# Experts evaluated densely: every expert by matmul for every token, instead of gathered rows

## The chip, the cores and the metric

The kernel runs on one core of one Trainium2 chip. The metric is device time in microseconds (us) of that core for one execution, inputs and outputs in the chip's memory.

## The reference

One step of a streaming encoder layer for 1024 prompt tokens and 32 sample tokens, model width 1024, all in float32: gated linear attention, sparse attention, a merge, a layer norm, and then the part that the change touches, PEER, followed by a second layer norm. PEER picks, for each token and each of 8 heads, 16 out of 16384 single-neuron experts, and adds up what these 128 experts give:

```python
v1, i1 = lax.top_k(s1, P_TOPK)                 # 16 of 128 keys, first half
v2, i2 = lax.top_k(s2, P_TOPK)                 # 16 of 128 keys, second half
cand = v1[..., :, None] + v2[..., None, :]     # 256 candidates per head
cidx = i1[..., :, None] * P_NKEYS + i2[..., None, :]
sc, j = lax.top_k(cand, P_TOPK)
e = jnp.take_along_axis(cidx, j, axis=-1)      # expert numbers, 0 to 16383
g = jax.nn.softmax(sc, axis=-1)
a = jax.nn.gelu(jnp.einsum('nhkd,nd->nhk', pu[e], h), approximate=False)
out = jnp.einsum('nhk,nhkd->nd', (g * a), pv[e])
hs = layer_norm(DN_ALPHA * h + out, ln2_g, ln2_b)
```

`pu` and `pv` are tables of 16384 rows of 1024 floats (64 MiB each).

## The kernel before

The kernel is one program in stages: `gated_linear`, `project_attention`, `sparse_attention`, `merge`, and then `run_experts`, which alone the change rewrites. Tokens lie in 9 tiles: eight of 128 prompt tokens, and one of the 32 sample tokens. The merge leaves two copies of its result in the on-chip memory: `h1`, tokens on partitions, and `h1T`, features on partitions. Each engine runs its own list of instructions in order, and they wait for each other on semaphores.

`run_experts` has two kinds of work.

Selection. For a group of tiles (`GROUPS`, here 2, 4 and 3 tiles) TensorE forms the queries for one of 16 half-heads (L1379, 8 matmuls over the group's tokens) and their scores against the 128 keys (L1387), ScalarE copies both out, and VectorE takes the best 16 with `top16` (L1504 to L1511). For each tile `candidates` (L1517 to L1537) forms the 50 sums that can be among the best 16, and picks these. Then for each of the 8 heads three VectorE instructions (L1596, L1600, L1602) turn places into expert numbers, and a softmax gives the weights (L1566 to L1574, the exponential on ScalarE, L1431).

Gathered experts. A tile has 8 turns of 16 rows. For each of the 16, GpSimd issues an indirect transfer that fetches for each of the 128 tokens the row of `pu` of its expert into ring `U` of 8 buffers (L1351), and one for `pv` into ring `V` (L1357). VectorE forms each token's dot product with `h1` (L1614), ScalarE the gelu once per turn (L1471). ScalarE then builds a diagonal matrix of the 128 weights (L1461), and TensorE multiplies it with the fetched rows and adds this up in PSUM (L1412, two matmuls of 512 columns). The V rows run one turn behind the U rows. The sample tile is folded: its 32 tokens take four partitions each, so it needs 2 turns. That makes 66 turns, 1056 fetches of each table. The selection of the later tiles lies between these rows in the same lists (`extras`, `turns`), and some of the tiles are run by a loop of the hardware. At a tile's end `boundary` copies the sum out and runs `layer_norm` (L983 to L995), and SyncE stores the tile (L1307).

## Time and profile before

| | us |
|---|---|
| median of 3 runs | 5072.81 (5067.66 to 5076.1) |
| profiled execution, from its first to its last instruction (span) | 4854.9 |
| median less span | 217.9 |
| TensorE busy | 3808.4 (78%) |
| VectorE busy | 2587.8 (53%) |
| GpSimd busy | 2443.7 (50%) |
| ScalarE busy | 821.8 (17%) |
| bytes moved | 1185 MB, mean 244 GB/s |

No total time is known for the profiled execution itself beyond its span; what lies around the span is taken as the difference to the median. Busy shares are means over stages that differ: up to 1592 us the kernel is in the stages ahead of `run_experts`, where TensorE does most and the memory hardly anything; from about 1690 us to the end the gathers run. A TensorE matmul of float32 has two records in the trace, each with a weight load (PEld), so four records stand for two matmuls. "PEclk" is the granted share of TensorE's full clock.

### The profile page before, as it was taken

How to read it: one execution, taken by the hardware profiler on the slowest of the kernel's cores; microseconds unless marked ns; L12 is line 12 of the kernel's file. 1: busy time of each engine (PE TensorE's matmuls, PEld its weight loads, DVE VectorE, ACT ScalarE, POOL GpSimd, SP SyncE). 2: the span in 40 equal slices, each digit the busy share in tenths (PEclk: the TensorE clock that was granted, in tenths of full speed). 3: DMA queues.
4: the chain of work that ended last, by engine and by line, in shares of the span. 5: the costliest groups of instructions: out<-in, count | busy, mean ns of one | idle time of the engine just before them, and what ended most of it. 6: DMA issues, size and time to landing. Idle time of an engine off the chain costs nothing.

```text
span 4854.9 us, 35025 instructions
## 1 busy us (share of the span) xinstructions
PE 3808.4 (78%) x10196; PEld 1735.7 (36%) x10196; DVE 2587.8 (53%) x5932; ACT 821.8 (17%) x1886; POOL 2443.7 (50%) x2256
## 2 busy tenths in 40 slices
PE   9899898878999667888676667677778667667677
PEld 4444445545664523333222222223234222222222
DVE  0323239997214675666565465465556656445453
ACT  1210123332100111111111111111111111111111
POOL 0000000000000077777777777777777777777776
PEclk9889989987799889999999999999999999999999
DMA  2100100000210499999999999999999999999998
GB/s 82 36 2 2 55 19 20 14 7 1 70 35 27 128 340 347 354 333 332 355 364 363 366 367 360 367 372 362 362 364 388 352 355 355 359 359 353 352 368 320
DMA packets 405562, 1185.00 MB, mean 244 GB/s; under 512 B 39936, under 2 KB 125248, under 8 KB 405264
## 3 DMA queue, kind: packets, MB, share of 16 engines
q0 software_dynamic: 304384, 1107.96, 61.2%
q1 hardware_dynamic: 101008, 74.99, 5.1%
q8 instruction: 81, 1.33, 0.1%
q14 instruction: 89, 0.73, 0.0%
HBM read 1176.60 MB, written 6.20 MB: 244 GB/s over the span
## 4 chain that ended last, share of the span: by engine, by line
POOL 20%; DMA 17%; PE 15%; issue 9%; DVE 5%; ACT 1%; POOLq 0%; DVEq 0%; SPq 0%; ACTq 0%
DMA v_rows<-in_pv,v_rows_at 14%; PE acc L1412 11%; POOL u_rows L1351 10%; POOL v_rows L1357 9%; PE pq_ps L1379 4%; DMA u_rows<-in_pu,u_rows_at 2%; DVE u_rows L1614 1%; PE key_ps L1387 0%; DVE key_at L1507 0%; DVE one_hot L1600 0%; ACT diag L1461 0%; DVE one_hot L1596 0%; DVE key_top L1504 0%; DVE top_at L1507 0%; DVE expert_f L1602 0%
## 5 line engine op out<-in xcount | busy, mean ns | idle before, releaser
L1412 PE MATMUL acc<-v_rows,diag 128*128 128x512 f32 (+1 forms) x4224 | 2064.5, 623 | 840.6 <-DMA v_rows<-in_pv,v_rows_at 587.5
L1614 DVE CUSTOM_DVE_ANT_0 u_rows<-u_rows,late 128x1024 f32<-128x1024 f32 x1056 | 1274.2, 1226 | 1061.5 <-DMA u_rows<-in_pu,u_rows_at 1054.7
L1412 PEld LDWEIGHTS acc<-v_rows,diag 128*128 128x128 f32 (+1 forms) x4224 | 751.2, 192 | 2135.1 <-issue 1261.4
L1357 POOL DMA_INDIRECT v_rows<-in_pv,v_rows_at x1056 | 1225.1, 1160 | 325.3 <-issue 235.8
L1351 POOL DMA_INDIRECT u_rows<-in_pu,u_rows_at x1056 | 1179.8, 1117 | 369.9 <-issue 291.3
L1461 ACT ACTIVATE diag<-ident_sb,expert_w 128x128 f32<-128x128 f32 x1024 | 379.7, 397 | 1451.4 <-PE acc L1412 1364.6
L1338 POOL COPY u_rows_at<-expert 128x16 uint32<-128x16 uint32 (+1 forms) x66 | 20.2, 306 | 1193.2 <-DVE expert L1605 1180.8
L1379 PE MATMUL pq_ps<-xT_sb,w_pq_sb 128*128 128x256 f32 (+2 forms) x768 | 238.8, 465 | 8.2 <-DMA iota_sb<-in_iota 7.6
L306 POOL DMA_DIRECT2D out_gla_p<-gla_S x4 | 2.3, 587 | 480.9 <-DVE gla_S L630 480.9
L1504 DVE MAX8 key_top<-key_scores 128x8 f32<-128x128 f32 (+1 forms) x288 | 68.1, 283 | 271.2 <-ACT key_scores L1447 171.3
L930 DVE MAX8 m<-score 128x8 f32<-128x384 f32 (+6 forms) x209 | 183.4, 878 | 5.3
L744 PE MATMUL att_pg<-xT_sb,w_b 128*128 128x352 f32 x384 | 155.7, 571 | 34.9 <-DVE mT L968 34.9
L1379 PEld LDWEIGHTS pq_ps<-xT_sb,w_pq_sb 128*128 128x128 f32 x768 | 147.0, 193 | 97.2 <-issue 77.7
L932 DVE MATCH_REPLACE8 score<-m,score 128x384 f32<-128x384 f32 (+6 forms) x209 | 179.9, 861 | 0.0
L335 PE MATMUL gla_pp<-xT_sb,w_gk 128*128 128x352 f32 x384 | 163.3, 538 | 3.9 <-ACT late L458 3.6
L155 PE MATMUL zps<-w_dsa,xT_sb 128*128 128x512 f32 (+3 forms) x432 | 142.8, 491 | 8.4 <-DMA w_dsa<-in_w_in 8.4
L630 DVE SCALAR_TENSOR_TENSOR gla_S<-gla_S,dec,gla_pu 128x128 f32<-128x128 f32 x128 | 44.5, 348 | 171.7 <-PE gla_pu L403 168.3
L1075 PE MATMUL mg_pm<-w_out_sb,mT 128*128 128x512 f32 (+1 forms) x288 | 125.0, 593 | 1.7 <-DVE mT L1114 1.7
L744 PEld LDWEIGHTS att_pg<-xT_sb,w_b 128*128 128x128 f32 x384 | 90.4, 242 | 100.2 <-issue 76.6
L1054 PE MATMUL mg_pm<-xT_sb,w_merge 128*128 128x352 f32 x384 | 119.5, 465 | 5.6 <-DMA w_merge<-in_w_pa 5.6
L761 PE MATMUL att_ps<-kT,aqT 64*128 64x512 f32 (+3 forms) x192 | 98.0, 627 | 19.8 <-DVE mx L955 18.1
L1440 ACT COPY pqT<-pq_ps 128x256 f32<-128x256 f32 (+2 forms) x48 | 21.7, 452 | 525.0 <-PE pq_ps L1379 525.0
(207 smaller groups left out, 3045.9 us busy)
## 6 DMA issues: line engine op xcount, KB each, us to landing
w_pq_sb<-in_w_pq SPq DMA_DIRECT2D x48, 512.0 KB, 12.6
u_rows<-in_pu,u_rows_at POOLq DMA_INDIRECT x1056, 6.2
v_rows<-in_pv,v_rows_at POOLq DMA_INDIRECT x1056, 6.2
xT_sb<-in_xT SPq DMA_DIRECT2D x8, 528.0 KB, 7.0
w_gvr<-in_w_in SPq DMA_DIRECT2D x2, 2048.0 KB, 13.0
w_gk<-in_w_in SPq DMA_DIRECT2D x8, 512.0 KB, 6.1
w_dsa<-in_w_in SPq DMA_DIRECT2D x2, 2048.0 KB, 10.3
w_b<-in_w_in SPq DMA_DIRECT2D x8, 512.0 KB, 4.2
```

The source lines that it names most:

```text
L155: last = pe.matmul(zps[0:ROWS[t], t % 2, c * 512:c * 512 + b - a], xT[:, k, tok(t)], w[:, k, a:b], start=(k == 0), stop=(k == KD - 1))
L335: last = pe.matmul(pp[:, c, 0:b - a], wk[:, h % 2, part, kk, :], xT[:, kk, a:b], start=(kk == 0), stop=(kk == KD - 1))
L744: last = pe.matmul(pg[:, 0:b - a], wb[:, f % 2, lo + kk, :], rhs[:, kk, a:b], start=(kk == 0), stop=(kk == kn - 1))
L930: link.add(dve.max(m8[0:R, r % 2, :], s))
L932: link.add(dve.match_replace(s, m8[0:R, r % 2, :], s, GONE))
L1075: last = pe.matmul(pm[0:R, 2 * (t % 2) + c, :], mT[:, kk, tok(t)], wo[:, kk, c * 512:(c + 1) * 512], start=(kk == 0), stop=(kk == KD - 1))
L1351: pool.indirect_dma_start(out=U[:, j % RING, :], out_offset=None, in_=io["pu"], in_offset=bass.IndirectOffsetOnAxis(ap=atu[:, b, j:j + 1], ...
L1357: pool.indirect_dma_start(out=V[:, j % RING, :], out_offset=None, in_=io["pv"], in_offset=bass.IndirectOffsetOnAxis(ap=atv[:, b, j:j + 1], ...
L1379: last = pe.matmul(pq[:, i % 2, 0:e - a], wq[:, i % 2, kk, :], h1T[:, kk, a:e], start=(kk == 0), stop=(kk == KD - 1))
L1412: last = pe.matmul(acc[0:R, c * 512:(c + 1) * 512], dg[:, j % DG, 0:R], V[:, j % RING, c * 512:(c + 1) * 512], start=False, stop=False)
L1461: act.activation(dg[:, j % DG, 0:ROWS[tile]], src, ACT.Copy, scale=wt[:, 1 - b, j:j + 1]).then_inc(diag_done, 1)
L1614: dve.tensor_tensor_reduce(U[:, j % RING, :], U[:, j % RING, :], h1[:, t, :], 1.0, 0.0, ALU.mult, ALU.add, dots[:, b, j:j + 1]).then_inc(d ...
```

## The change

`run_experts` no longer gathers. It evaluates all 16384 experts for every token by matmul, and multiplies with a matrix of gates that is zero for the experts that a token hasn't picked.

- The experts lie in 128 blocks of 128 (`NBLK`). The tokens are in three groups of 2, 3 and 4 tiles, 256, 384 and 416 tokens, and each group goes over all 128 blocks. For a block TensorE multiplies the turned block of `pu` with `h1T` (8 matmuls over the group's tokens, into `up`), ScalarE takes the gelu, VectorE multiplies with the block's gates in `gring`.
- Four blocks (`SB`) make a superblock. A *unit* is one tile and one half of the width: 4 matmuls of 512 columns, one for each block of the superblock, weights from `gring` with a step of 4 floats, moving data the rows of `pv`. VectorE adds the unit's PSUM to `h1` (`add`). The units of a superblock run during the blocks of the next one (`allot`): 1, 1 or 2 and 2 in each block in the three groups. The last ones come behind the last block ("rest").
- `pu` has to lie with features on partitions. In the first group TensorE turns each block (`turn_block`, 8 transposes one block ahead), ScalarE copies it, and SyncE also writes it to memory (`utd`), from where groups two and three read it.
- The gates: selection is as before up to expert numbers and softmax. Then the tile's 128 choices are transposed ("turn"), and for each token VectorE makes two 128x128 one-hot matrices (`two` from the expert number modulo 128, `one` from its quotient, times the weight) and TensorE multiplies them to a 128x128 matrix, the token's gates for all experts ("gate", 4 tokens in a step). ScalarE copies them to `stage`, and GpSimd writes 16 tokens at a time to memory (`gd`). SyncE reads the part of a group and a superblock back in pieces of 256 bytes.
- The selection of the first group stands ahead of all blocks. That of the next group is spread behind the first 114 blocks of the current one, in shares given by `cost` (`beside`), and the norms of the group before stand behind its blocks 6, 8, and so on. All engines follow the one order of `program()`.
- All loops are written out.

```diff
--- before.py
+++ after.py
...
-    GROUPS = [[0, 1], [2, 3, 4, 5], [6, 7, 8]]
+    GROUPS = [[0, 1], [2, 3, 4], [5, 6, 7, 8]]
+    NBLK = NKEYS
+    SB = 4
+    NS = NBLK // SB
+    VR = 2 * SB
+    UR = 3
+    GR = 3
+    SUB = 16
+    QT = 4
...
+    UNITS = [[(t, c) for t in GROUPS[g] for c in range(2)] for g in range(NG)]
...
+    def allot(S, q):
+
+        n = len(UNITS[S // NS])
+        return range(n * q // SB, n * (q + 1) // SB)
...
+    def unit_bank(S, i):
+
+        n = units_through(S) - len(UNITS[S // NS]) + i
+        first = units_through(NS - 1)
+        if n < first:
+            return n % 2, n - 2
+        m = n - first
+        return m % 4, n - 4 if m >= 4 else first - 2 + m if m < 2 else -1
...
+    def select_steps(g):
+        out = [("query", g, b) for b in range(NB + 1)]
+        for t in GROUPS[g]:
+            out.append(("cand", t))
+            out += [("pick", t, h) for h in range(PH)]
+            out += [("soft", t), ("turn", t)]
+            out += [("gate", t, u) for u in range(ROWS[t] // QT)]
+        return out
+
+    def cost(s):
+        return {"query": 1.4 * len(GROUPS[s[1]]) if s[0] == "query" else 0, "cand": 14.0, "pick": 2.7, "soft": 3.0, "turn": 0.5, "gate": 1.5}[s[0]]
+
+    def beside(g):
+
+        out = [[] for _ in range(NBLK)]
+        if g + 1 < NG:
+            steps = select_steps(g + 1)
+            total = sum(cost(s) for s in steps)
+            at = 0.0
+            for s in steps:
+                out[int(at / total * (NBLK - 14))].append(s)
+                at += cost(s)
+        if g:
+            for i, t in enumerate(GROUPS[g - 1]):
+                out[SB + 2 + 2 * i].append(("norm", t))
+        return out
+
+    def program():
+
+        for s in select_steps(0):
+            yield s
+        yield ("first",)
+        for g in range(NG):
+            side = beside(g)
+            for b in range(NBLK):
+                yield ("block", g, b)
+                for s in side[b]:
+                    yield s
+        yield ("rest",)
+        for t in GROUPS[-1]:
+            yield ("norm", t)
+
+    fill, units, subtile = {}, {}, {}
+    for g in range(NG):
...
+        un = sb("u_nat", [P, 2, D])
+        ut = sb("u_turned", [P, UR, KD, P])
+        gring = sb("gate_ring", [P, GR, MAXN, SB])
+        gl = sb("gelu", [P, 2, MAXN])
+        vr = sb("v_rows", [P, VR, D])
...
+        up = ctx.enter_context(nc.psum_tensor("u_ps", [P, 2, 512], F32))
+        vp = ctx.enter_context(nc.psum_tensor("v_ps", [P, 4, 512], F32))
+        sp_ = ctx.enter_context(nc.psum_tensor("side_ps", [P, 2, 512], F32))
...
+        utd = nc.dram_tensor("u_turned_d", [NBLK, P, D], F32, kind="Internal").ap()
+        gd = nc.dram_tensor("gates_d", [NT // SUB, P, NS, SUB * SB], F32, kind="Internal").ap()
...
+                def load_nat(b):
+                    if b >= 2:
+                        sp.wait_ge(t_ready, 2 * (b - 1))
+                    sp.dma_start(un[:, b % 2, :], puv[b]).then_inc(un_in[b % 2], 16)
...
+                def load_rows(n):
+                    if n >= VR:
+                        sp.wait_ge(unit_ready, units_through((n - VR) // SB))
+                    sp.dma_start(vr[:, n % VR, :], pvv[n % NBLK]).then_inc(v_in[n % VR], 16)
...
+                    sp.dma_start(gring[:, S % GR, 0:(e - a) * SUB, :].rearrange("p (s t) i -> p s (t i)", t=SUB),
+                                 gd[a:e, :, s, :].rearrange("s p x -> p s x")).then_inc(g_in[S % GR], 16)
...
+                stored = 0
+                for s in program():
+                    if s[0] == "first":
+                        load_gates(0)
+                        load_gates(1)
+                    elif s[0] == "block":
+                        _, g, b = s
+                        n = g * NBLK + b
+                        S, q = divmod(n, SB)
+                        if q == 0 and S >= 1:
+                            if S + 1 < NG * NS:
+                                load_gates(S + 1)
+                            if S >= 2:
+                                for x in range(SB):
+                                    load_rows(S * SB + x)
+                        if g == 0:
+                            if b + 2 < NBLK:
+                                load_nat(b + 2)
+                            sp.wait_ge(t_copied, 2 * (b + 1))
+                            sp.dma_start(utd[b], ut[:, b % UR, :, :].rearrange("p k e -> p (k e)")).then_inc(ut_out[b % UR], 16)
+                        if NBLK <= n + 2 < MAIN:
+                            load_turned(n + 2)
+                        if (g, b) == (1, 0):
+                            sp.wait_ge(t_ready, 2 * NBLK)
+                            sp.dma_start(gain, io["ln2_g"].to_broadcast([P, D])).then_inc(ln_in, 16)
+                            sp.dma_start(offset, io["ln2_b"].to_broadcast([P, D])).then_inc(ln_in, 16)
+                        if g and b >= NBLK // 2 and stored < GROUPS[g][0]:
...
-                            pool.indirect_dma_start(out=U[:, j % RING, :], out_offset=None, in_=io["pu"],
-                                                    in_offset=bass.IndirectOffsetOnAxis(ap=atu[:, b, j:j + 1], axis=0)).then_inc(u_in[j % RING], 16)
...
+                def turn_block(b):
+                    pe.wait_ge(un_in[b % 2], 16 * (b // 2 + 1))
+                    for half in range(2):
+                        if b:
+                            pe.wait_ge(t_copied, 2 * (b - 1) + half + 1)
+                        for kk in range(4 * half, 4 * half + 4):
+                            last = pe.transpose(vp[:, 2 + half, (kk % 4) * P:(kk % 4 + 1) * P], un[:, b % 2, kk * P:(kk + 1) * P], ident[:])
+                        last.then_inc(t_ready, 1)
...
+                        last = pe.matmul(vp[0:R, bank, :], gring[:, S % GR, x:x + R, q], vr[:, (S * SB + q) % VR, c * 512:(c + 1) * 512],
+                                         start=(q == 0), stop=(q == SB - 1))
...
-                            last = pe.matmul(acc[0:R, c * 512:(c + 1) * 512], dg[:, j % DG, 0:R], V[:, j % RING, c * 512:(c + 1) * 512],
-                                             start=False, stop=False)
...
+                        if g == 0 and b + 1 < NBLK:
+                            turn_block(b + 1)
+                        if g == 0:
+                            pe.wait_ge(t_copied, 2 * (b + 1))
+                        else:
+                            loads = sum(1 for m in range(NBLK, n + 1) if m % UR == n % UR)
+                            pe.wait_ge(ut_in[n % UR], 16 * loads)
+                        if n >= 2:
+                            pe.wait_ge(u_used, n - 1)
...
+                            last = pe.matmul(up[:, n % 2, 0:e - a], ut[:, n % UR, kk, :], h1T[:, kk, a:e], start=(kk == 0), stop=(kk == KD - 1))
...
+                        for k in range(QT):
+                            last = pe.matmul(sp_[:, m % 2, k * P:(k + 1) * P], two[:, n % 2, k, :], one[:, n % 2, k, :], start=True, stop=True)
...
+                        act.activation(gl[:, n % 2, 0:e - a], up[:, n % 2, 0:e - a], ACT.Gelu).then_inc(u_used, 1)
...
-                        dve.tensor_tensor_reduce(U[:, j % RING, :], U[:, j % RING, :], h1[:, t, :], 1.0, 0.0, ALU.mult, ALU.add,
-                                                 dots[:, b, j:j + 1]).then_inc(dot_done, 1)
...
+                def gate(t, u):
+                    n = units[t, u]
+                    if u == 0:
+                        dve.wait_ge(side_copied, fill["tr", t] + 1)
+                    if n >= 2:
+                        pt, pu_ = (t, u - 2) if u >= 2 else (t - 1, ROWS[t - 1] // QT + u - 2)
+                        dve.wait_ge(side_ready, fill["gt", pt, pu_] + 1)
+                    for k in range(QT):
+                        x = u * QT + k
+                        dve.tensor_scalar(two[:, n % 2, k, :], line[:], chosenT[:, 1, x:x + 1], None, ALU.is_equal)
+                        last = dve.tensor_scalar(one[:, n % 2, k, :], line[:], chosenT[:, 0, x:x + 1], chosenT[:, 2, x:x + 1], ALU.is_equal, ALU.mult)
...
+                        w = gring[:, S % GR, 0:e - a, q]
+                        dve.tensor_tensor(w, w, gl[:, n % 2, 0:e - a], ALU.mult).then_inc(w_ready, 1)
+                        if S:
+                            for i in allot(S - 1, q):
+                                add(S - 1, i)
```

## Rows read from the trace of the kernel before

**Rows 1.** The page: busy time, share and instructions of each engine; slices; queues; memory.
```profile
span 4854.9 us, 35025 instructions
PE 3808.4 (78%) x10196; PEld 1735.7 (36%) x10196; DVE 2587.8 (53%) x5932; ACT 821.8 (17%) x1886; POOL 2443.7 (50%) x2256
...
q0 software_dynamic: 304384, 1107.96, 61.2%
```

**Rows 2.** Windows: stretch, length, busy time of engines, PEclk, DMA share, GB/s.
```profile
1440.00:1560.00 120.00, 118.33 (x324) 57.15 (x324) 45.09 (x67) 9.03 (x16) 0.00 (x0) 1.00 0.09 28
...
1592.00:1690.00 98.00, 67.96 (x324) 58.60 (x324) 59.24 (x354) 16.32 (x36) 3.66 (x5) 0.85 0.43 125
...
2350.00:4832.00 2482.00, 1779.60 (x3809) 671.69 (x3809) 1363.74 (x2901) 379.54 (x992) 1944.78 (x1797) 0.97 0.97 363
```

**Rows 3.** Waits from 1733 us on: who waited for whom: us, times, longest.
```profile
DVE u_rows L1614 <- DMA u_rows<-in_pu,u_rows_at: 1050.0, 652, 4.7
...
PE acc L1412 <- DMA v_rows<-in_pv,v_rows_at: 587.5, 586, 3.7
```

**Rows 4.** Chain in order of time: start, length, eight matmuls of 512 columns.
```profile
1806.75 6.87 PE pq_ps L1379 x16
```

**Rows 5.** Timeline, matmuls of 352 columns: start, length, instructions.
```profile
1423.26 4.90 PE L1054 MATMUL mg_pm<-xT_sb,w_merge 128*128 128x352 f32 x16
...
1430.36 4.90 PE L1054 MATMUL mg_pm<-xT_sb,w_merge 128*128 128x352 f32 x16
```

**Rows 6.** Timeline, first selection: matmuls of 128 and of 256 columns.
```profile
1612.74 0.61 PE L1387 MATMUL key_ps<-pk_sb,pqT 128*128 128x128 f32 x4
...
1613.18 3.62 PE L1379 MATMUL pq_ps<-xT_sb,w_pq_sb 128*128 128x256 f32 x16
...
1616.64 0.61 PE L1387 MATMUL key_ps<-pk_sb,pqT 128*128 128x128 f32 x4
```

**Rows 7.** Timeline, eight transposes.
```profile
1583.53 1.09 PE L1066 MATMUL mg_pm<-ident_sb,late 128*128 128x128 f32 x8
```

**Rows 8.** Timeline of VectorE: last top-16 of the queries; candidates done; first pick.
```profile
1668.33 0.29 DVE L1507 FIND_INDEX8 key_at<-key_top,key_scores 128x8 uint32<-128x128 f32 x1
...
1681.57 0.23 DVE L1537 CAST top_at_f<-top_at 128x128 f32<-128x128 uint32 x1
1681.83 0.99 DVE L1596 TENSOR_TENSOR one_hot<-iota_sb,top_at_f 128x800 f32<-128x800 f32 x1
...
1684.91 0.17 DVE L1605 CAST expert<-expert_f 128x16 uint32<-128x16 f32 x1
```

**Rows 9.** Timeline, first softmax.
```profile
1727.99 0.16 DVE L1566 COPY total<-top 128x8 f32<-128x8 f32 x1
...
1729.41 0.29 DVE L1574 TENSOR_TENSOR weight<-top,total 128x128 f32<-128x128 f32 x1
```

**Rows 10.** Timeline, a 128x128 VectorE operation and the next one behind it.
```profile
1592.28 0.16 DVE L1488 TENSOR_SCALAR alpha_ident<-ident_sb 128x128 f32<-128x128 f32 x1
1592.40 0.09 DVE L1489 MEMSET fold<- 128x32 f32 x1
```

**Rows 11.** Groups by form from 1580 us on: count, busy us, mean ns.
```profile
L1634 DVE COPY y<-acc 128x1024 f32<-128x1024 f32 x8 | 9.8, 1223 | 10.8 <-PE acc L1419 10.8
...
L1521 DVE TENSOR_SCALAR key_at_f<-key_at_f 128x128 f32<-128x128 f32 x8 | 1.8, 227 | 0.3
...
L1440 ACT COPY pqT<-pq_ps 128x512 f32<-128x512 f32 x16 | 9.4, 586 | 251.5 <-PE pq_ps L1379 251.5
```

**Rows 12.** Transfers: timeline of a 2 MiB load and its reader; issues with KB and landing.
```profile
522.08 4.23 SPq L114 DMA_DIRECT2D w_dsa<-in_w_in  x3
...
529.87 8.70 PE L155 MATMUL zps<-w_dsa,xT_sb 128*128 128x512 f32 x13 [8.36 <-DMA w_dsa<-in_w_in]
...
w_b<-in_w_in SPq DMA_DIRECT2D x8, 512.0 KB, 4.2
...
x_tok<-in_x_p SPq DMA_DIRECT2D x8, 512.0 KB, 3.6
```

**Rows 13.** Timeline of the last tile's norm and store.
```profile
4847.08 1.27 DVE L983 BATCH_NORM_STATS2 ln_st<-y 32x6 f32<-32x512 f32 x2
...
4852.53 0.33 SPq L1307 DMA_DIRECT2D out_y_s<-y  x1
```

689 lines of the change are left out of this document (334 added, 355 removed).

## Prediction

> **What bounds the kernel now.** I read the page first, then windows by stage, then waits. The page puts TensorE at 78% of the span and everything else near half [rows 1]. The windows split that: where the gathers run, the DMA engines are busy 0.97 of the time at 363 GB/s, while TensorE has 1780 of 2482 us, VectorE 1364 and GpSimd 1945 [rows 2]. The waits say which ends last: VectorE waits 1050 us for rows of `pu`, TensorE 588 us for rows of `pv` [rows 3]. So the stretch from 1733 us to the end is bound by memory traffic. The gathers' queue moves 1108 MB [rows 1], and no engine but the DMA is full. A dense evaluation has far fewer bytes and far more multiplications, so what matters is TensorE's price for a matmul.
>
> **The prices of a matmul.** Eight matmuls of 512 columns take 6.87 us, 0.859 each [rows 4]. Twelve of 352 lie between two starts 7.10 us apart, 0.592 each [rows 5]. Eight of 256 take 1616.64 - 1613.18 = 3.46 us, 0.433 each, and two of 128 take 0.44 us, 0.22 each [rows 6]. Price goes by columns, and a dense stretch runs at clock 1.00 (the 2.4 GHz level) with 118.3 of 120 us busy [rows 2]. The line from 352 to 512 gives 0.645 for 384 columns and 0.699 for 416. Eight transposes take 1.09 us [rows 7].
>
> **What stays.** All up to the first candidates, done at 1681.8 us of the span [rows 8]. Loads of the first query weights move from SyncE's queue to GpSimd's, and 5 MiB of `pu` and `pv` are issued beside them; a query step there takes 3.9 us and has two buffers, so I cost this at nothing (at most 10 us, if one load is late).
>
> **What goes.** Everything of 1685 to 4855 us that isn't selection: 2112 indirect transfers, their dot products, diagonals and 2112 matmuls of 512 columns, all of it on or beside the path that ends.
>
> **Selection of the first group, now alone.** Before, its picks lay beside the first gathers. For tile 0: 8 picks at 3.05 us (1681.83 to 1685.08 with the cast that goes, 3.25) [rows 8] are 24.4. The softmax took 1.7 us [rows 9], and with three integer steps, a copy and the exponential's table change it is about 4. Transposing the choices is 1.5. Then 32 gate steps of 8 VectorE operations 128x128. Such an operation is 0.16 us long but the next begins after 0.12 [rows 10]; a strided one is 0.227 [rows 11]. I take 0.14, 1.1 us a step (TensorE's four matmuls are 0.9), so 35 us. That makes 66. Tile 1 has the candidates too, 1668.6 to 1681.8 = 13.1 [rows 8], so 79. The blocks start at 1681.8 + 66 + 79 = 1827, plus 3 for the first turned block and what isn't hidden of the gates' way out and back: 1830.
>
> **The blocks, TensorE alone.** Dots: 1024 matmuls in each group, 443 + 660 + 716 = 1819 us. Units: 32 superblocks x 18 tile halves x 4 = 2304 matmuls x 0.859 = 1979. Transposes: 128 x 1.09 = 140. Sum 3938 us. By group a block is 1.09 + 3.46 + 3.44 = 7.99, then 5.16 + 5.15 = 10.31, then 5.59 + 6.87 = 12.46 us, and x 128 that is 1023, 1320 and 1595.
>
> Does something else set the block? ScalarE has a gelu and two copies of 0.59 us [rows 11], VectorE a product of at most 0.7 and one or two adds of 0.65 (half of the 1.22 us for 1024 elements from PSUM [rows 11]). Selection adds to VectorE some 320 us in group one and 370 in group two, 2.5 and 2.9 a block. It stays below half. The product of block n has all of block n+1 to finish, and only a superblock's first unit needs it at once. So TensorE is the bound, and the rest costs through waits inside a block.
>
> **Selection beside blocks.** Queries for 3 tiles: 16 x (8 x 0.645 + 3 x 0.22) = 93 us of TensorE; for 4 tiles 16 x (8 x 0.699 + 4 x 0.22) = 104.
>
> Gates are the added wait. TensorE's gate matmuls wait for VectorE's one-hots. VectorE makes them only after the adds of the same block, which wait for TensorE's units, and behind TensorE's waiting matmul stands its whole next block. So a block with k gate steps costs TensorE 0.65 (add) + 0.2 (two handovers) + 1.1 k + 0.9 (the last step's own matmuls). The shares in `cost` put 333 units of weight for group two over 114 blocks, 2.92 each, and the 96 gate steps of 1.5 on some 49 blocks, k = 1.95: 49 x 3.9 = 191 us. For group three it is 408 units, 3.58 each, 104 steps on 44 blocks, k = 2.4: 44 x 4.36 = 192. The softmax and the transposed choices make TensorE wait as well, 5 us a tile, 15 and 20. Candidates hold VectorE for 13 us, of which blocks of 8 to 10 us absorb most: 3 a tile, 9 and 12.
>
> **The queue of group one.** At a superblock's first block SyncE waits for the last unit of the superblock before last, and then issues in this order: gates (0.5 MiB in 256-byte pieces), four blocks of `pv` (2 MiB), and only then the block of `pu` that TensorE turns at the start of the very next block. A 2 MiB load lands 7.8 us after issue, 512 KB in 3.6, so 1.4 for each further 512 KB; pieces of 512 bytes instead of 4 KB add 0.6 [rows 12], and for 256 I take 1.3. The late block lands after 3.6 + 5 x 1.4 + 1.3 = 11.9 us, and TensorE is there after 8.0. That is a stall of 3.9 us where nothing else lengthens the block. Gate and query blocks do (about 12 us). Some 40 blocks with picks and the last 14 don't, 13 superblocks: 50 us. In groups two and three the turned block is wanted two blocks later, over 20 us, so nothing.
>
> The Trainium skill's page "DMA: Bandwidth & Descriptors" (section Specifications) asks for at least 512 bytes a piece for full rate. If the gates' pieces cost double, the late block lands 1.4 us later and the sum grows by 18 us. No 256-byte load of this size is in the trace.
>
> **The sum.** Group one 1023 + 93 + 191 + 15 + 9 + 50 = 1381, group two 1320 + 104 + 192 + 20 + 12 = 1648, group three 1595: 4624. The end has four norms in a row, 5.45 us each from first to store [rows 13], and a store, 25; before, only one such norm stood there. Span 1830 + 4624 + 25 = 6479 us. Around it I leave 218 us, the median less the span before, which no row explains. That gives 6697, say 6700 us, 32% slower. Bytes fall to about 610 MB (three times `pv`, four passes over `pu`, gates out and back), some 130 GB/s, but that resource is no longer the one that ends last.
>
> **Bounds of the unknown costs.** One-hots at 0.12 us lie inside TensorE's 0.9; with the adds hidden too, and no stall, the sum falls by 230 to 6470. Never below nothing: each unknown is a wait or an operation that is added. Above: at 0.227 us an operation a step is 1.8, and 264 steps x 0.7 = 185, so 6885. If the late block of `pu` stalls every superblock of group one by 12 us, 384 - 50 = 334, so 7030.
>
> **The rivals.** (a) *One-hot steps are slow*, as above, 6885. For it: the only 128x128 operation with two numbers in its row that comes in numbers took 0.227 us, and ScalarE's copy of gates writes in pieces of four floats. Against: that one was strided, the one-hots are not. (b) *Traffic of group one*, 7030. For it: one queue, loads issued late, and a write of 512 KB for each block beside. Against: 1.9 MB a block at 8 to 12 us is 160 to 240 GB/s, below the 363 that the gathers reached. (c) *Weight loads of the units*. They read `gring` with a step of four floats; none in the trace does so. A load of 128 weights has a spacing of 0.11 us when packed (four in 0.44 [rows 6]), and the matmul record beside it 0.43, so it may become 3.9 times dearer before it shows. At five times it is 0.55, and 4608 records x 0.12 = 553 us: 7250. The Trainium skill's page "Advanced Engine Details and Errata" (section SBUF Cachelines) says that reads which meet a new 16-byte line each time are penalised, and a step of four floats is that; it gives no factor. No row bears on it. (d) *Not slower after all.* The place is the price of a float32 matmul. The blocks have 4855 - 1830 - 25 = 3000 us before the change breaks even; after 686 us of selection and waits that leaves 2314 for work that costs 3938 by the rows, so a matmul of 512 columns would have to take 0.50 us instead of 0.859. At half the price the kernel ends at 6700 - 1969 = 4730 us. Three rows of other widths and the dense window say it doesn't. That the change doesn't do what it says would need gathers to remain; none does.
>
> **How the numbers follow.** Chances: 0.57 for the forecast (6570 to 6830), 0.08 for less (waits hidden, to 6450), 0.15 for (a), 0.12 for (b), 0.06 for (c), 0.02 for (d). The range 6450 to 7100 leaves out (c), (d) and the far end of (b). About 0.2% is what a measurement of this kernel can tell from no change; all cases but (d) lie far above it, so slower has 0.98, and the rest is shared.
>
> **What would show it.** After: TensorE busy over 85% of the span, the blocks starting near 1830 us; blocks of 8.0, 10.3 and 12.5 us where nothing is beside; units at 0.43 us a record; TensorE idle by 2 us before gate matmuls, put down to VectorE's one-hots, and by 4 us before transposes, put down to loads of `pu`, every fourth block; DMA share below a half; no wait on transfers in groups two and three. It is wrong if record times differ from 0.43 us, if weight loads end last, or if group three is longer than 1.6 ms.

## The result, and the profile after

The changed kernel takes 6820.84 us (median, 6811.45 to 6827.22) against 5070.24 us (5054.55 to 5076.1) before: a ratio of 1.345, 95% interval 1.341 to 1.349. It is 34.5% slower. The forecast was 6700 us with a range of 6450 to 7100.

The sign and the range held. But the median is nearer to 6700 than the argument deserves: two errors of opposite sign nearly cancelled, as the stages show.

The page of the kernel after: span, busy time of TensorE and VectorE, granted clock by fortieths of the span, memory traffic.

```profile
span 6809.6 us, 53234 instructions
PE 6146.8 (90%) x19815; PEld 3981.6 (58%) x19815; DVE 2480.7 (36%) x6822; ACT 884.4 (13%) x1666; POOL 82.8 (1%) x127
...
PEclk8799888699799989898999989899999999999999
...
HBM read 541.16 MB, written 142.52 MB: 100 GB/s over the span
```

TensorE is busy for 90% of the span (78% before [rows 1]), memory traffic has fallen from 244 to 100 GB/s (687 MB moved, where the forecast had about 610), and no engine but TensorE is near its limit. That is the picture the prediction drew. The digits of PEclk are what it did not draw: 8s stand among the 9s in group one and the first half of group two, while group three is 9 throughout.

Windows of the kernel after: selection of the first group, then group one, two and three (columns as in [rows 2]: length, busy time of TensorE, its weight loads, VectorE, ScalarE, GpSimd, then PEclk, DMA share, GB/s).

```profile
1592.00:1892.00 300.00, 153.81 (x862) 127.94 (x861) 238.54 (x1014) 53.10 (x103) 22.59 (x32) 0.82 0.28 102
1892.00:3405.00 1513.00, 1306.05 (x5196) 1047.65 (x5196) 506.80 (x1758) 270.88 (x526) 29.32 (x43) 0.91 0.49 166
3405.00:5159.00 1754.00, 1616.46 (x4798) 1076.57 (x4797) 667.90 (x2151) 160.41 (x302) 26.26 (x40) 0.95 0.34 112
5159.00:6785.00 1626.00, 1625.32 (x4144) 941.21 (x4142) 313.09 (x415) 75.77 (x138) 0.00 (x0) 1.00 0.30 100
```

Here TensorE's idle time of a group is its length less its busy time: 207 us in group one, 138 in group two, under 1 in group three. The waits name it (us in total, times, longest):

```profile
PE side_ps L1496 <- DVE hots L1678: 324.3, 215, 2.6
...
PE v_ps L1415 <- DMA u_nat<-in_pu: 59.5, 15, 5.4
...
PE side_ps L1472 <- DMA w_pq_sb<-in_w_pq: 19.8, 9, 9.4
```

L1496 are the gates' matmuls, L1678 the one-hot with the weight; 43 us of their waits lie ahead of the blocks, 144 in group one, 137 in group two. L1415 are the transposes of a block of `pu`. These are the two waits that the prediction named, with 281 us in the two groups where its terms leave 203, and 59.5 where it had 50.

The blocks themselves. The timeline at the end of group one has two blocks with nothing beside, and group three is uniform (start, length; the record of a last matmul runs over its successor's start, so intervals are read between starts):

```profile
3386.65 3.61 PE L1434 MATMUL v_ps<-v_rows,gate_ring 128*128 128x512 f32 x8
3390.10 1.04 PE L1415 MATMUL v_ps<-ident_sb,u_nat 128*128 128x128 f32 x8
3390.97 3.62 PE L1456 MATMUL u_ps<-xT_sb,u_turned 128*128 128x256 f32 x16
3394.43 3.61 PE L1434 MATMUL v_ps<-v_rows,gate_ring 128*128 128x512 f32 x8
...
6009.64 7.03 PE L1434 MATMUL v_ps<-v_rows,gate_ring 128*128 128x512 f32 x16
6016.51 5.75 PE L1456 MATMUL u_ps<-xT_sb,u_turned 128*128 128x416 f32 x16
6022.10 7.03 PE L1434 MATMUL v_ps<-v_rows,gate_ring 128*128 128x512 f32 x16
```

A block is 7.78 us in group one (3386.65 to 3394.43; forecast 7.99) and 12.46 in group three (6009.64 to 6022.10; forecast 12.46). In group three half the blocks take that and the others 12.56 or 12.70, which makes its 10 us over the forecast. The prices of a matmul were right within 1%. What is over in group one are the transposes: eight take 0.87 us from start to start (3390.10 to 3390.97), where the forecast took the record's length, 1.09.

And a block with gates, in group two:

```profile
4368.79 3.60 PE L1434 MATMUL v_ps<-v_rows,gate_ring 128*128 128x512 f32 x8
4374.98 1.16 PE L1496 MATMUL side_ps<-hots 128*128 128x128 f32 x8 [2.59 <-DVE hots L1678]
4376.79 1.78 PE L1496 MATMUL side_ps<-hots 128*128 128x128 f32 x8 [0.65 <-DVE hots L1678]
4378.35 6.42 PE L1456 MATMUL u_ps<-xT_sb,u_turned 128*128 128x384 f32 x16
```

The wait in brackets is the forecast one. What follows is not: the second step's eight matmul records last 1.78 us where the first's last 1.16, and the sixteen of the dots take 6.42 us where the same sixteen take 5.32 in blocks without gates. TensorE runs at the lower of its two levels (1.2 instead of 2.4 GHz) for a part of what follows such waits. The same stands behind a late block of `pu`:

```profile
2178.47 1.54 PE L1415 MATMUL v_ps<-ident_sb,u_nat 128*128 128x128 f32 x8 [3.46 <-DMA u_nat<-in_pu]
2179.80 4.90 PE L1456 MATMUL u_ps<-xT_sb,u_turned 128*128 128x256 f32 x16
2184.53 3.61 PE L1434 MATMUL v_ps<-v_rows,gate_ring 128*128 128x512 f32 x8
...
3030.86 1.09 PE L1415 MATMUL v_ps<-ident_sb,u_nat 128*128 128x128 f32 x8 [3.92 <-DMA u_nat<-in_pu]
3031.80 3.62 PE L1456 MATMUL u_ps<-xT_sb,u_turned 128*128 128x256 f32 x16
3035.25 3.61 PE L1434 MATMUL v_ps<-v_rows,gate_ring 128*128 128x512 f32 x8
```

The 3.46 us are the forecast stall (3.9). Behind it eight transposes take 1.33 us instead of 0.87 and the dots 4.73 instead of 3.46: another 1.7 us. At 3342.94, behind a wait of 4.44 us, the eight take 1.76 us from start to start, twice 0.87, which is the lower level throughout. Thirteen of the 15 waits for a late block last 3.46 to 5.39 us. Slow work of this kind follows twelve of them, but not the one of 3.92 us at 3030.86, behind which the dots take 3.45 us. So the length of a wait alone does not tell what it costs.

By stage, forecast and measured (the forecast with each group's last units in the group after it, where the trace has them):

| stage | forecast us | measured us | difference |
|---|---|---|---|
| up to the blocks | 1830 | 1892 | +62 |
| group one, busy / idle | 1188 / 179 | 1306 / 207 | +118 / +28 |
| group two, busy / idle | 1511 / 130 | 1616 / 138 | +105 / +8 |
| group three | 1616 | 1626 | +10 |
| end | 25 | 25 | 0 |
| span | 6479 | 6810 | +331 |
| around the span | 218 | 2 | -216 |
| time | 6697 | 6811 | +114 |

The profiled execution took 6811.45 us for a span of 6809.6. Nothing lies around it.

### The profile page after: what moved, and what is told of

It reads as the page before. It is cut to its first block, busy times and chain, and to the rows that moved or that the text cites. A ratio compares the mean times of both kernels' runs of the same rounds, so it can differ in the third digit from the quotient of the medians.

```text
span 6809.6 us, 53234 instructions
## 1 busy us (share of the span) xinstructions
PE 6146.8 (90%) x19815; PEld 3981.6 (58%) x19815; DVE 2480.7 (36%) x6822; ACT 884.4 (13%) x1666; POOL 82.8 (1%) x127
## 4 chain that ended last, share of the span: by engine, by line
PE 64%; DVE 8%; DMA 3%; SPq 1%; issue 0%; ACT 0%; DVEq 0%; POOLq 0%
PE v_ps L1434 28%; PE u_ps L1456 27%; PE side_ps L1496 4%; DVE hots L1678 3%; PE side_ps L1472 3%; DVE hots L1677 3%; PE v_ps L1415 2%; DMA u_nat<-in_pu 2%; DVE late L1693 1%; DMA w_pq_sb<-in_w_pq 1%; SPq L1313 1%; PE side_ps L1479 0%; DVE hots L1638 0%; DVE hots L1641 0%; DVE expert_f L1643 0%
## 5 line engine op out<-in xcount | busy, mean ns | idle before, releaser
L1434 PE MATMUL v_ps<-v_rows,gate_ring 128*128 128x512 f32 (+1 forms) x4608 | 2043.4, 593 | 0.0
L1456 PE MATMUL u_ps<-xT_sb,u_turned 128*128 128x256 f32 (+2 forms) x6144 | 1940.9, 470 | 0.0
L1434 PEld LDWEIGHTS v_ps<-v_rows,gate_ring 128*128 128x128 f32 (+1 forms) x4608 | 1320.2, 290 | 602.9 <-issue 167.0
L1456 PEld LDWEIGHTS u_ps<-xT_sb,u_turned 128*128 128x128 f32 x6144 | 1191.1, 197 | 676.9 <-issue 375.3
L1715 DVE TENSOR_TENSOR gate_ring<-gate_ring,gelu 128x256 f32<-128x256 f32 (+2 forms) x384 | 310.3, 808 | 1894.7 <-ACT gelu L1521 1876.3
L1693 DVE TENSOR_TENSOR late<-late,v_ps 128x512 f32<-128x512 f32 (+1 forms) x558 | 382.9, 686 | 1268.7 <-PE v_ps L1434 1268.6
L1496 PE MATMUL side_ps<-hots 128*128 128x128 f32 x2112 | 413.2, 361 | 325.3 <-DVE hots L1678 324.3
L1496 PEld LDWEIGHTS side_ps<-hots 128*128 128x128 f32 x2112 | 358.9, 257 | 420.1 <-DVE hots L1678 418.9
L1678 DVE TENSOR_SCALAR hots<-line,chosen_t 128x128 f32<-128x128 f32 x1056 | 360.7, 342 | 0.0
L1677 DVE TENSOR_SCALAR hots<-line,chosen_t 128x128 f32<-128x128 f32 x1056 | 296.5, 281 | 7.5 <-ACT chosen_t L1552 3.6
L1472 PE MATMUL side_ps<-xT_sb,w_pq_sb 128*128 128x256 f32 (+2 forms) x768 | 239.3, 466 | 20.6 <-DMA w_pq_sb<-in_w_pq 19.8
L1415 PE MATMUL v_ps<-ident_sb,u_nat 128*128 128x128 f32 x1024 | 166.2, 316 | 59.9 <-DMA u_nat<-in_pu 59.5
L1415 PEld LDWEIGHTS v_ps<-ident_sb,u_nat 128*128 128x128 f32 x1024 | 147.5, 167 | 88.3 <-DMA u_nat<-in_pu 70.0
```

The lines of the kernel that those rows point to most:

```text
L1415: last = pe.transpose(vp[:, 2 + half, (kk % 4) * P:(kk % 4 + 1) * P], un[:, b % 2, kk * P:(kk + 1) * P], ident[:])
L1434: last = pe.matmul(vp[0:R, bank, :], gring[:, S % GR, x:x + R, q], vr[:, (S * SB + q) % VR, c * 512:(c + 1) * 512], start=(q == 0), stop=( ...
L1456: last = pe.matmul(up[:, n % 2, 0:e - a], ut[:, n % UR, kk, :], h1T[:, kk, a:e], start=(kk == 0), stop=(kk == KD - 1))
L1472: last = pe.matmul(sp_[:, m % 2, 0:e - a], wq[:, i % 2, kk, :], h1T[:, kk, a:e], start=(kk == 0), stop=(kk == KD - 1))
L1496: last = pe.matmul(sp_[:, m % 2, k * P:(k + 1) * P], two[:, n % 2, k, :], one[:, n % 2, k, :], start=True, stop=True)
L1677: dve.tensor_scalar(two[:, n % 2, k, :], line[:], chosenT[:, 1, x:x + 1], None, ALU.is_equal)
```

## The experiments

The question was where +331 and -216 come from, and whether the waits carry more than their own length. The theory (A in most runs): a wait of TensorE costs itself and then clock. Rivals: strided weight loads, traffic, or work of another kind slowed TensorE in groups one and two. The first four runs and the kernel before beside them ran on one chip, as did the next four, and the last three. Between such sets the kernel before differs by up to 1.2% (5012, 5031 and 5048 us, and 5070 in the set of the result), and the kernel after has a set of its own. So differences of that size are read from the stages in the traces. Group three takes 1625 or 1626 us in the kernel after and in the float32 runs of two other sets that leave it alone, so TensorE's stages can be compared across them.

**One-hots ahead of the adds.** VectorE makes a block's one-hots before it waits for the block's units, where all the side steps of the block are gates.

```diff
                         dve.tensor_tensor(w, w, gl[:, n % 2, 0:e - a], ALU.mult).then_inc(w_ready, 1)
+                        m = at_ + 1
+                        while m < len(order) and order[m][0] not in ("block", "rest"):
+                            m += 1
+                        if all(x[0] == "gate" for x in order[at_ + 1:m]):
+                            for x in range(at_ + 1, m):
+                                gate(order[x][1], order[x][2])
+                                skip.add(x)
                         if S:
```

> All against the changed kernel (median 6821 us, span 6810). In every block whose side steps are gate steps alone, VectorE makes the one-hots before the adds of that block instead of behind them, so that they are made while TensorE runs the units. The work is the same. Theory A: TensorE's waits for one-hots (281 us in groups one and two, 2.6 us at most each) are what pulls the granted clock from 1.00 in group three down to 0.91 and 0.95, so both go together: waits below 100 us, clock at 0.96 or more in groups one and two, 300 to 400 us less, span 6410 to 6510. Theory B: the clock falls because the 128-column matmuls and transposes are short, whatever the waits: the clock stays at 0.91 and 0.95 and only the waits go, 180 to 250 us less, span 6560 to 6630.

6475.59 us (6473.81 to 6477.36). Windows of groups one and two:

```profile
1901.00:3244.00 1343.00, 1226.75 (x5201) 980.40 (x5200) 502.26 (x1757) 267.25 (x526) 29.32 (x43) 0.96 0.55 187
3244.00:4825.00 1581.00, 1538.78 (x4799) 1021.29 (x4798) 662.94 (x2151) 160.42 (x302) 26.27 (x40) 0.99 0.37 125
```

The two groups are 343 us shorter. The waits for one-hots in them fell by 212 us (281 to 69), those for `u_nat` rose by 27 (60 to 87, the shorter blocks meet the same late load), and TensorE's busy time for the same instructions fell by 157 (1306 to 1227, 1616 to 1539), with PEclk up from 0.91 and 0.95 to 0.96 and 0.99. So beside 212 us of waits, 157 us of busy time came back, most of it as clock. The forecast had 203 us for the waits, and nothing for the 157, which are the largest piece of +331. They came from an order in VectorE's list and are no property of the dense evaluation.

**The late block first.** SyncE issues the load of `pu` ahead of the gates and rows of `pv` at a superblock's first block.

```diff
+                        if g == 0 and b + 2 < NBLK:
+                            load_nat(b + 2)
                         if q == 0 and S >= 1:
...
                         if g == 0:
-                            if b + 2 < NBLK:
-                                load_nat(b + 2)
```

> Group one only: at a superblock's first block SyncE issues the block of the first table that is turned next ahead of the gates and the four blocks of the second table, instead of behind them. Order of the queue is the cause: TensorE's 60 us of waits for that block (15 times, up to 5.4 us) vanish and the clock in group one rises a little: 60 to 110 us less, span 6700 to 6750. Traffic as such is the cause: the waits go over to the blocks behind it in the queue, less than 20 us change.

6732.6 us (6716.95 to 6733.35). The waits for `u_nat` fell from 59.5 us to 2.1, and group one went from 1513 to 1426:

```profile
1905.00:3331.00 1426.00, 1277.39 (x5193) 1026.95 (x5192) 506.40 (x1757) 268.78 (x526) 29.32 (x43) 0.93 0.52 176
```

57 us of wait went, and 29 of busy time with it (1306 to 1277).

**A wait in every block of group three.** TensorE waits for the product of its own block before it goes on to the units, a wait of 1.5 us in each of the 128 blocks.

```diff
                         last.then_inc(u_ready, 1)
+                        if g == NG - 1:
+                            pe.wait_ge(w_ready, n + 1)
```

> Group three has no work beside its blocks, runs at clock 1.00 and is busy for 1625 of 1626 us. Here TensorE waits in each of its 128 blocks, between dots and units, for the gelu and the product of that same block: 0.52 + 0.92 us and three handovers, about 1.85 us, 237 us in all. Theory A (waits of 2 us lower the clock as well): the clock of group three falls to 0.93 to 0.97, and the span grows by 290 to 360 us, to 7100 to 7170. Theory B (they don't): the clock stays at 0.99 or more, the span grows by 220 to 250 us, to 7030 to 7060.

7063.63 us (7057.09 to 7070.16). It lies between the two expected ranges. The wait, group three, and two blocks of it:

```profile
PE v_ps L1434 <- DVE gate_ring L1717: 198.5, 128, 1.6
...
5179.00:7043.00 1864.00, 1665.48 (x4144) 934.17 (x4143) 308.82 (x414) 75.83 (x138) 0.00 (x0) 1.00 0.26 87
...
6000.07 7.26 PE L1434 MATMUL v_ps<-v_rows,gate_ring 128*128 128x512 f32 x16 [1.53 <-DVE gate_ring L1717]
6007.16 5.75 PE L1456 MATMUL u_ps<-xT_sb,u_turned 128*128 128x416 f32 x16
6014.44 7.26 PE L1434 MATMUL v_ps<-v_rows,gate_ring 128*128 128x512 f32 x16 [1.53 <-DVE gate_ring L1717]
```

The group is 238 us longer for 198.5 us of waits. A block takes 14.37 us instead of 12.46: 1.53 of idle, 0.16 because the matmuls ahead of the wait show their whole length (5.75 us instead of the 5.59 from start to start), and 0.22 in the units behind it (7.09 us from start to start instead of 6.87). PEclk stays at 1.00. So the simple form of the theory, that each wait costs clock, is false: one wait of 1.5 us between 13 us of dense work costs none. Strings of small matmuls with a wait before each cost clock, and so did twelve of the thirteen long waits for a late block.

The run also gives a measure of what isn't clock: busy time rose by 40 us (1625 to 1665) for 128 waits at a clock of 1.00, some 0.3 us a wait.

**Packed weights for the units.** They read their weights from consecutive places instead of with a step of four floats (other numbers, so the output is not the layer's).

```diff
-                        last = pe.matmul(vp[0:R, bank, :], gring[:, S % GR, x:x + R, q], ...
+                        last = pe.matmul(vp[0:R, bank, :], gring[:, S % GR].rearrange("p t i -> p (t i)")[:, 4 * x + q * R:4 * x + q * R + R], ...
```

> The units' weights are read as packed columns from the same buffer instead of with a step of four floats. That gives each matmul the gates of other tokens and experts, so what comes out isn't the layer's result; instructions, waits and sizes are the same. The weight loads fall from 309 to 190 ns. Hidden behind 427 ns of matmul records, they cost nothing today: time within 0.2%, span 6800 to 6820. If part of them shows: 20 us less or more than that.

6795.11 us (6785.23 to 6811.1), with the groups at 1502, 1751 and 1626 us: no difference that counts. The median lies 0.4% below that of the kernel after, in another set; the profiled execution took 6811.1 us against 6811.45. The weight loads of the kernel after and of this one (count, busy us, mean ns):

```profile
L1434 PEld LDWEIGHTS v_ps<-v_rows,gate_ring 128*128 128x128 f32 x4096 | 1253.4, 309 | 452.2 <-issue 16.3
...
L1434 PEld LDWEIGHTS v_ps<-v_rows,gate_ring 128*128 128x128 f32 x4096 | 778.2, 190 | 884.3 <-issue 843.9
```

The stride makes a load 1.6 times as long, and 309 ns still lie beside a matmul record of 430. The Trainium skill's page "Advanced Engine Details and Errata" (section SBUF Cachelines) says that a new 16-byte line at each access is penalised; the trace agrees, and has the size that the page leaves open. Rival (c) had the mechanism right: weights with a step load more slowly. By its own sum nothing would show below a factor of 3.9, and the factor is 1.6.

**The kernel before, traced again.** Unchanged.

> The kernel before, unchanged, for a second trace of it. Question: where are the 218 us that lie between the span of the first trace (4854.9) and the median of its timed runs? Theory A: nothing lies around the span; the span of an execution ends some 2 us below its time, and the first trace was itself of a shorter execution. Then the time and the span agree within 3 us, near 5010 to 5060 both, and the added 150 to 200 us lie in the gather stretch (1733 us to the end), as a lower rate than 363 GB/s at the same 0.97 share of the DMA engines. Rival B (the sum's): the span is again 4850 to 4860, and 160 to 220 us of the time lie outside it.

Time 5025.88 us, span 5023.7. The page's execution had a span of 4854.9. Windows of the first trace and of the second, from 1690 us to near the end:

```profile
1690.00:4832.00 3142.00, 2288.99 (x4997) 888.54 (x4998) 1782.15 (x4107) 478.08 (x1248) 2435.25 (x2240) 0.96 0.97 359
...
1690.00:5000.00 3310.00, 2335.23 (x4995) 909.75 (x4996) 1797.61 (x4212) 477.65 (x1248) 2445.45 (x2243) 0.93 0.92 340
```

Theory A holds for what lies around a span: 2 us here, and 2.1 to 2.2 in each of the 21 timed executions of this kernel in the three sets. From the first indirect load of `pu` to the last it is 3122 us in the first trace and 3270 in the second, with 359 and 340 GB/s in the windows above. So the first trace is of a shorter execution than any of the timed ones (5003 us is the shortest on record). Its own time isn't on record; with 2 us around the span it would be 4857 us, an estimate. Why it was shorter stays open. In the second trace TensorE has 147 us of waits that are put down to its own issue, which the first has not.

**Work added into the waits.** Before each gate step TensorE multiplies 512 columns that nobody reads, into the bank that the step then overwrites.

```diff
-                        pe.wait_ge(hots_ready, n + 1)
                         free(m)
+                        pe.matmul(sp_[:, m % 2, 0:512], ident[:], h1T[:, 0, 0:512], start=True, stop=True)
+                        pe.wait_ge(hots_ready, n + 1)
```

> The kernel after with work added: ahead of each gate step, TensorE multiplies 512 columns (0.86 us) into the bank that the step overwrites anyway, while it would wait for the one-hots. All orders stay. Theory A (the missing 220 us of groups one and two are granted clock lost to the waits of strings of gates): the filler lies in the waits, waits for the one-hots fall from 324 to under 120 us, the clock of the two groups rises from 0.91 and 0.95 to 0.95 or more, and the time falls though 200 steps x 0.86 us of work come in: 6600 to 6720. Rival B (the slower TensorE there has another cause, such as the shape of the matmuls or the stores beside): clock and time stay, 6800 to 6850, or the time rises where the filler sticks out.

6697.11 us (6682.14 to 6703.94): 1.8% less than the kernel after, with more work. Groups one and two, and a string of gates:

```profile
1886.00:3330.00 1444.00, 1291.37 (x5390) 988.68 (x5390) 507.02 (x1758) 265.63 (x526) 29.38 (x43) 0.98 0.51 174
3330.00:5029.00 1699.00, 1620.07 (x5004) 1045.01 (x5003) 666.68 (x2150) 160.66 (x302) 26.33 (x40) 1.00 0.34 116
...
4368.94 1.16 PE L1497 MATMUL side_ps<-hots 128*128 128x128 f32 x8 [1.73 <-DVE hots L1679]
4369.93 1.02 PE L1494 MATMUL side_ps<-xT_sb,ident_sb 128*128 128x512 f32 x2
...
4373.55 5.33 PE L1456 MATMUL u_ps<-xT_sb,u_turned 128*128 128x384 f32 x16
```

The clock is 0.98 and 1.00, and the dots behind the string take 5.33 us again (6.42 above). The two groups hold 200 such multiplications, 200 x 0.86 = 172 us. Less these, busy time is 1291 - 83 = 1208 and 1620 - 89 = 1531, against 1306 and 1616: 183 us came back although order, data and semaphores are the same. The waits for one-hots fell by 114 (281 to 167), since the filler lies in them, and 172 - 183 - 114 = -125 is the change of the two groups (3267 to 3143). One number missed: the waits were to fall below 120 us in all and are 169, since ahead of the first step of a block 1.7 of 2.6 us remain. This is the run that shows clock lost by idle time as a cause of its own: no work was removed. The filler also puts wide matmuls among the small ones, but in the first run, which left the small matmuls as they were, the clock came back as well.

**All three reorderings.** As the first two, and the first rows of `pv` are loaded behind the first turned choices instead of at the start.

> Both reorderings together (VectorE makes the one-hots ahead of the adds in blocks whose side steps are all gates; SyncE issues the late block of pu first at a superblock), and the rows of pv are loaded after the first turned choices instead of at the start of the selection. All float32, the same values. Theory A (each removed wait costs itself and the clock behind it, and they are independent): from 6475.6 the 87 us of waits for u_nat go with some 20 us of clock, and of 17 us of waits for w_pq before the blocks 15 go: 6350 (6330 to 6375). Rival B (the two gains share the same lost clock, and each has taken all of it alone): only the waits that are left go, less than 87 in all, 6390 to 6430.

6329.69 us (6325.38 to 6340.5), at the lower end of theory A's 6330 to 6375. Groups one and two:

```profile
1883.00:3095.00 1212.00, 1179.75 (x5197) 948.33 (x5196) 501.75 (x1757) 264.32 (x526) 29.32 (x43) 1.00 0.60 207
3095.00:4672.00 1577.00, 1534.43 (x4796) 1018.73 (x4795) 662.74 (x2150) 160.41 (x302) 26.26 (x40) 1.00 0.37 125
```

At a clock of 1.00 TensorE is busy for 1180 and 1534 us, and in group three for 1626 as everywhere. The forecast's busy terms were 1188, 1511 and 1616. So its count of work was right, and the rest was idle time and clock. One part missed: the waits for query weights stayed (19.0 us in all, 19.8 in the kernel after), so the rows of `pv` loaded beside them were not their cause.

**Query weights by SyncE again.** For the first group only, as before the change.

```diff
+                    if s[0] == "query" and s[1] == 0 and s[2] + 2 < NB:
+                        load_query(s[2] + 2)
...
-                load(0, 0)
-                load(0, 1)
```

> The kernel after with the first group's 16 loads of query weights issued by SyncE again, as before the change; GpSimd keeps those of groups two and three. Leaving the loads of pv out of the way did nothing to these waits (19.0 us against 19.8), so the 5 MiB beside them are not their cause. Theory A (the move to GpSimd's queue is: each issue there takes 0.88 us, 1.79 for the first two, and the step goes from 3.9 to 4.3 us): the waits of 17 us before the blocks fall below 5, the steps go back to 3.9 to 4.0 us, and the blocks start 12 to 20 us sooner after the last merge; the time falls by 10 to 20 us, 6800 to 6812. Rival B (the copy of the scores, or their buffers, set the step): the step stays 4.3, the waits move to another name, and the time stays.

6805.06 us (6785.58 to 6829.46), not to be told from the kernel after. Waits ahead of the blocks, and two steps of its queries:

```profile
PE side_ps L1482 <- DMA iota_sb<-in_iota: 9.7, 1, 9.7
PE side_ps L1482 <- DMA w_pq_sb<-in_w_pq: 6.1, 3, 5.5
...
1638.80 3.69 PE L1482 MATMUL side_ps<-xT_sb,w_pq_sb 128*128 128x256 f32 x16
1642.33 0.61 PE L1489 MATMUL side_ps<-pk_sb,pqT 128*128 128x128 f32 x4
1643.05 3.69 PE L1482 MATMUL side_ps<-xT_sb,w_pq_sb 128*128 128x256 f32 x16
```

The weights' waits fell from 17.4 to 6.1 us, and a wait for the constants behind them in the same queue took the place of the first. From the last merge step to the first block it is 289.9 us in both kernels. Theory A fell: the queue was not what made queries slow. A step is 4.24 us here and 3.90 before (1645.14 to 1649.04 in that trace), because the next query starts 0.72 us after the scores do instead of 0.44. By the code, queries and scores now share two side buffers, and each waits until the one before last is copied; that this is the cause was not tried by itself.

**Units and dots in bfloat16.** They read the upper halves of the same float32 values, so operands are truncated; bytes, loops and waits stay. Once alone, once on top of the three reorderings.

```diff
+        ut16 = ut[:].rearrange("p u k e -> p (u k e)").bitcast(BF)
...
+        def top_half(view, start, count, step=1):
+            first = 2 * start + 1
+            return view[:, first:first + 2 * step * (count - 1) + 1:2 * step]
...
-                            last = pe.matmul(up[:, n % 2, 0:e - a], ut[:, n % UR, kk, :], h1T[:, kk, a:e], start=(kk == 0), stop=(kk == KD - 1))
+                            last = pe.matmul(up[:, n % 2, 0:e - a], top_half(ut16, ((n % UR) * KD + kk) * P, P), top_half(h16, kk * NT + a, e - a), start=(kk == 0), stop=(kk == KD - 1))
```

> The kernel after with units and dots reading the upper two bytes of the same float32 values as bfloat16 (operands truncated, so less precise); no reordering. The records of the run with everything showed 0.23 us for 512 columns. Theory A (with TensorE's work down to a quarter, its waits for one-hots and for the late block of pu are still on the path, as VectorE's chains and the loads now set the block): 4550 to 4800, that is 130 to 380 above the 4418 of the run with the reorderings. Rival B (once TensorE is fast its waits no longer matter, another resource ends last anyway): 4400 to 4460.

> As the run with both reorderings, but units and dots read the upper two bytes of the same float32 values as bfloat16 (step of two), so their operands are truncated and the result is less precise; bytes moved, loops and waits stay. It asks for the step on which the sign hung: the price of a float32 matmul. Theory A (price by columns, four passes for float32, one for bfloat16, the step of two free): a 512-column matmul costs 0.21 to 0.22 us instead of 0.86, TensorE has about 2.8, 3.4 and 4 us of work a block, and another resource bounds each group: VectorE's selection in groups one and two, the traffic everywhere (251, 196 and 163 MB at most at 363 GB/s are 692, 541 and 448 us). Total 3900 to 4400 us, below the kernel before. Rival B (the step of two makes a read twice as dear): 0.43 us for 512 columns, TensorE bound again, 4300 to 4700. Rival C (weight loads of 128x128 bind at 0.2 to 0.3 us each): records 0.3 us apart, near 4500.

Alone 4557.9 us (4548.91 to 4560.3), a ratio of 0.9015 (0.8967 to 0.9063) to the kernel before in the same set. With the reorderings 4417.75 us (4413.31 to 4426.0), 0.8817 (0.8797 to 0.8837), 18 us above the expected range. Timeline, then TensorE's waits, of the latter:

```profile
3628.99 1.99 PE L1444 MATMUL v_ps<-v_rows,gate_ring 128*128 128x512 bf16 x8
3630.82 1.52 PE L1466 MATMUL u_ps<-xT_sb,u_turned 128*128 128x384 bf16 x8
...
PE side_ps L1506 <- DVE hots L1688: 296.0, 240, 3.8
PE u_ps L1466 <- DMA u_turned<-u_turned_d: 271.1, 45, 8.4
```

Eight matmuls of 512 columns take 1.83 us, 0.229 each against 0.859 in float32: 3.75 times less. Rival B's 0.43 us, a read made twice as dear by the step of two, did not come; what the step costs was not tried by itself. TensorE is then no longer the bound: groups one to three take 887, 910 and 699 us, their DMA shares are 0.84, 0.64 and 0.69, and next to the one-hots stands a wait that the kernel after does not have, 271 us for the stored transposes of `pu`. This settles the step that the sign rested on. The dense evaluation lost to the gathers by the price of a float32 matmul, as rival (d) put it. At about a quarter of that price, and with less precise operands, it beats them by 10%, and by 12% with the reorderings. The reorderings are worth 140 us here (4558 to 4418, two sets), less than their 491 in float32 (6821 to 6330, two sets); that the waits for loads take their place is argued, not tried.

**The best of these with the queries by SyncE.**

> The run with everything in bfloat16 and SyncE issuing the first group's query weights. Theory A: 10 to 20 us from the start of the blocks, and nothing else: 4400 (4395 to 4410). Rival B: SyncE has its loads of pv behind those of the query weights now, and what that takes away is lost again at the first superblocks: 4418.

4413.85 us (4394.36 to 4426.39), 0.8723 (0.8670 to 0.8776) to the kernel before in its set. It can't be told from 4418, as rival B has it and as the same edit did in float32; but the four executions spread over 32 us, so theory A's gain of 10 to 20 us is not excluded by the time alone.

## Why the prediction was right, and where it was not

**Prices of a matmul: right.** Blocks of 7.78 and 12.46 us against 7.99 and 12.46, and busy times at full clock within 1.6% of the terms in each group (run with all reorderings). The term of the transposes was 0.22 us a block too large, 28 us in all. That the change is slower followed from these prices alone: without any wait in the blocks the sum is 1830 + 1188 + 1511 + 1616 + 25 = 6170 us, 22% above the kernel before. One of the prediction's signs of being wrong came up narrowly, group three longer than 1.6 ms: it is 1626 us, or 1605 without group two's last units. Its blocks are within 2% of 12.46 us and no weight load ends last, so this tells little against the prices.

**Start of the blocks, 1830: 62 us short.** The term of a gate step was mis-sized. It took 0.14 us for an operation of VectorE from an operation without a number per partition [rows 10], and noted the row of 0.227 [rows 11] as a rival. That row's operation was misread: by the code it has one number, the same for all partitions, and not two. The pair of one-hots takes 0.45 us, a step 1.81:

```profile
L1678 DVE TENSOR_SCALAR hots<-line,chosen_t 128x128 f32<-128x128 f32 x384 | 131.1, 341 | 0.0
L1677 DVE TENSOR_SCALAR hots<-line,chosen_t 128x128 f32<-128x128 f32 x384 | 107.7, 281 | 0.5 <-ACT chosen_t L1552 0.3
...
1851.24 1.16 PE L1496 MATMUL side_ps<-hots 128*128 128x128 f32 x8 [0.65 <-DVE hots L1678]
1853.06 1.16 PE L1496 MATMUL side_ps<-hots 128*128 128x128 f32 x8 [0.66 <-DVE hots L1678]
```

64 steps x 0.7 = 45 us, just rival (a)'s price. It came out by luck: the one-hots are 0.28 and 0.34 us long and overlap, and only half of the pair's 0.45 equals that row. Another 11 us are queries, costed at nothing: 16 steps, from the first to the last 73.3 us against 62.0, whose steps are longer with either queue; where the load comes from makes no difference to the start of the blocks (289.9 us in both kernels). Some 12 are that the merge ended later in this execution, and the rest of the selection was a few shorter.

**Waits for one-hots: the place and the cause right, the size in two errors.** Idle time for gates was to be 105 and 98 us (the terms 191 and 192 less the gates' own matmuls) and is 144 and 137. Of the waits of softmax and candidates, 56 us in all, the two groups show none; why was not tried. Sum 259 forecast, 281 measured, so the two errors nearly cancel.

**The late block of `pu`: right**, 50 us forecast in 13 superblocks, 59.5 in 15 waits, and gone when the order of the queue is changed. No transfer was late in groups two and three. The stalls are 9.5 us over the term: thirteen are 4.4 us in the mean where 3.9 was forecast, and two short ones (2.43 and 0.30 us) come to them. The Trainium skill's page "DMA: Bandwidth & Descriptors" (section Specifications) asks for 512 bytes a piece, and at double price for the gates' 256-byte pieces it would have been 18 us, an estimate. The trace doesn't show that price: in group one the gates' loads of 512 KB land 4.5 us after issue in the median, where the sum had 4.9 (3.6 + 1.3).

**The clock: missing.** 223 of the 331 us are busy time beyond the forecast's in groups one and two. The text read the granted clock of 1.00 from a dense window [rows 2], used its prices for all blocks, and counted each new wait at its own length. A row of the same group stood beside it with 0.85 for the selection stage, where TensorE also waits between small matmuls. That was the sign to price the work behind a wait at another level. Not all of the 223 is clock. Against the run with all reorderings, where PEclk is 1.00, it is 126 + 82 = 208 us; the other 15 were work that the terms had too small. And of the 208 some 23 us may be what a wait adds to busy time at full clock (0.3 us for each of 75 waits fewer, an estimate from the run with waits in group three). The filler shows the cause apart from the waits (183 us returned with no work removed), the two reorderings show it together with them, and the run with waits in group three its limit. Which waits cost clock and which don't stays open beyond these cases.

**218 us around the span: wrong, and it hid the other error.** The term was the difference between the median and one trace's span, put into the sum as if it lay outside. Only 2 us lie around a span, in the kernel before and after; the rest is that the traced execution was shorter than the timed ones, and that has nothing to do with the kernel after. Without the term the forecast would have been 6481 us, 5% short. So the term had no row behind it, as the prediction says itself, and that 6697 came near 6811 is luck.

**The rivals.** (a) was half true, in the one-hots. (b) did not come: DMA share 0.49 in group one, and the stalls near their term. (c) has the mechanism, hidden. (d) names the true lever: float32 matmuls cost what the rows said, and at a lower price the sign turns.

## What to carry over

Count a wait of a busy TensorE at more than its length when it stands in a string of small matmuls: here 345 us of idle time in two groups came with 208 us of longer busy time, most of it clock. Where two engines pass work to and fro inside a block, look first at what the producing engine does ahead of it: moving VectorE's one-hots before its adds was worth 5% for no work. And before a median enters a sum that is made against a trace, ask whether the time outside the span exists at all, by an execution that has both a time and a span.

Against the price of bytes, a float32 matmul is dear: 0.86 us for 512 columns, against 0.23 in bfloat16. Dense evaluation of sparsely used rows turned from 1.35 times the gathers' time to 0.90 on that number, with truncated operands.
